# Turning the scan operands of a delta-rule recurrence: two 128x128 transposes and four ScalarE copies in place of eight 64x64 products with the identity

### Which function is being tuned?

```python
def wkv_scan(S0, r, decay, k, v, kk, a):
    def step(S, inp):
        r_t, w_t, k_t, v_t, kk_t, a_t = inp
        sa = jnp.einsum('bhvk,bhk->bhv', S, -kk_t)
        S = (S * w_t[:, :, None, :] + sa[..., None] * (kk_t * a_t)[:, :, None, :]
             + v_t[..., None] * k_t[:, :, None, :])
        return S, jnp.einsum('bhvk,bhk->bhv', S, r_t)
    xs = tuple(jnp.moveaxis(t.astype(jnp.float32), 1, 0) for t in (r, decay, k, v, kk, a))
    S, ys = lax.scan(step, S0.astype(jnp.float32), xs)
    return S.astype(S0.dtype), jnp.moveaxis(ys, 0, 1)
```

### What does the change do?

`turn` makes one transpose for each two head pairs (a block of 128 partitions by 128 elements) instead of four products of 64x64 with the identity. A transpose of the whole block puts both heads' features along the columns and the two pairs' tokens along the partitions, so heads lie in other halves than the later products want; `put_turned` therefore copies four blocks of 64 partitions x 128 elements, where `put` copied one of 128 x 256. The signal is given by the last of the four copies.

```diff
+        def put_turned(kind, i, bank, dst):
+
+            act.wait_ge(mm_of[kind], i + 1)
+            turned_heads = ps[:, bank, 0:PAIRS * C].rearrange("p (a h t) -> p a h t", a=2, h=2)
+            for h, r in enumerate(HALVES):
+                for x, from_r in enumerate(HALVES):
+                    ins = nc.scalar.copy(dst[r, x:PAIRS:2, :], turned_heads[from_r, :, h, :])
+            ins.then_inc(ev[kind], 1)
+
         act.wait_ge(m.first_stored, 32)
         for i in range(2):
-            put("tb", i, 4, btm[i % 3])
-            put("tk", i, 2, ktm[i % 3])
-            put("tv", i, 4, vtm[i % 2])
+            put_turned("tb", i, 4, btm[i % 3])
+            put_turned("tk", i, 2, ktm[i % 3])
+            put_turned("tv", i, 4, vtm[i % 2])
         for i in range(NCH):
             put("rhs", i, 0, rhs)
             put("u", i, 0, uu)
             if i + 2 < NCH:
-                put("tb", i + 2, 4, btm[(i + 2) % 3])
-                put("tk", i + 2, 2, ktm[(i + 2) % 3])
+                put_turned("tb", i + 2, 4, btm[(i + 2) % 3])
+                put_turned("tk", i + 2, 2, ktm[(i + 2) % 3])
...
             if i + 2 < NCH:
-                put("tv", i + 2, 4, vtm[i % 2])
+                put_turned("tv", i + 2, 4, vtm[i % 2])
...
         def turn(kind, bank, src):
-            for j in range(PAIRS):
-                for r in HALVES:
-                    mm = nc.tensor.matmul(ps[r, bank, C * j:C * j + C], src[r, j, :], ident[r, r], start=True, stop=True)
+            for a in range(2):
+                mm = nc.tensor.transpose(ps[:, bank, P * a:P * a + P], src[:, 2 * a:2 * a + 2, :].rearrange("p j t -> p (j t)"), ident)
             mm.then_inc(mm_of[kind], 1)
```

### What does the profiler show before the change?

The page is one execution under the profiler, slowest core; times in us unless marked ns, Lnnn a source line. Parts: engine busy times, 40 slices in busy tenths (PEclk is TensorE's granted clock), DMA queues, the critical chain, the costliest instruction groups (busy, mean ns, idle before and its releaser), DMA issues. The chain is left out here.

```text
span 789.0 us, 16786 instructions; the slowest of 8 cores (771.5 to 789.0 us)
## 1 busy us (share of the span) xinstructions
PE 641.8 (81%) x7359; PEld 551.2 (70%) x7359; DVE 333.9 (42%) x695; ACT 193.1 (24%) x411; POOL 81.8 (10%) x63
## 2 busy tenths in 40 slices
PE   3748899999999617284939789949999888999996
PEld 2318799897998617263828678844475677999996
DVE  0739254566774663353626354335345432000003
ACT  2324453454535101010202112110323221000001
POOL 0014433412131002002011010000000000000000
PEclk9959899999999958787978699979999987999999
DMA  8960302525082556665372640257000199978400
GB/s 236 347 229 1 82 27 63 132 56 113 28 194 79 147 156 205 201 258 135 74 221 54 220 169 4 65 153 291 31 1 1 46 319 364 310 275 294 153 2 29
DMA packets 92516, 113.70 MB, mean 144 GB/s; under 512 B 66230, under 2 KB 73622, under 8 KB 88892
## 3 DMA queue, kind: packets, MB, share of 16 engines
q1 hardware_dynamic: 92444, 112.64, 46.5%
HBM read 99.95 MB, written 12.67 MB: 143 GB/s over the span
## 5 line engine op out<-in xcount | busy, mean ns | idle before, releaser
L912 PE MATMUL ps<-hhi,whi 128*128 128x364 f32 (+1 forms) x288 | 99.0, 344 | 7.9 <-DVE hlo L708 7.9
L912 PE MATMUL ps<-hlo,whi 128*128 128x364 f32 (+1 forms) x288 | 96.2, 334 | 0.0
L912 PE MATMUL ps<-hhi,wlo 128*128 128x364 f32 (+1 forms) x288 | 96.0, 333 | 0.0
L1960 PE MATMUL ps<-h,ff_ring 128*128 128x136 f32 x704 | 87.2, 283 | 3.8 <-DVEq L1925 3.8
L1960 PEld LDWEIGHTS ps<-h,ff_ring 128*128 128x128 f32 x704 | 85.2, 194 | 4.1 <-issue 4.1
L912 PEld LDWEIGHTS ps<-hhi,whi 128*128 128x128 f32 x288 | 55.5, 193 | 13.9 <-issue 13.5
L912 PEld LDWEIGHTS ps<-hlo,whi 128*128 128x128 f32 x288 | 55.5, 193 | 0.2
L912 PEld LDWEIGHTS ps<-hhi,wlo 128*128 128x128 f32 x288 | 55.4, 192 | 0.0
L1931 DVE TENSOR_TENSOR act<-ps,sil 128x136 f32<-128x136 f32 x22 | 6.6, 300 | 113.4 <-PE ps L1960 113.4
L446 POOL TENSOR_TENSOR wlo<-wraw,whi 128x1024 fp32r<-128x1024 f32 x12 | 37.5, 3124 | 137.4 <-ACT whi L505 137.4
L1968 PE MATMUL ps<-act,ff_ring 128*128 128x136 f32 x352 | 44.2, 279 | 0.0
(11 more groups left out here) (284 smaller groups left out, 1127.0 us busy)
## 6 DMA issues: line engine op xcount, KB each, us to landing
late_slab<-in_ada_w SPq DMA_DIRECT2D x16, 1024.0 KB, 9.1
ff_ring<-in_w_gate SPq DMA_DIRECT2D x22, 512.0 KB, 5.8
ff_ring<-in_w_up SPq DMA_DIRECT2D x22, 512.0 KB, 6.8
ff_ring<-in_w_down SPq DMA_DIRECT2D x22, 512.0 KB, 7.9
wraw<-in_w_tiles SPq DMA_DIRECT2D x20, 512.0 KB, 4.3
ops<-scan SPq DMA_DIRECT2D x17, 512.0 KB, 7.3
slab<-in_ada_w SPq DMA_DIRECT2D x8, 1024.0 KB, 21.4
w_out<-in_w_out SPq DMA_DIRECT2D x8, 512.0 KB, 11.4
```

The source lines that it names most:

```text
L912: mm = nc.tensor.matmul(ps[:, 3 * u + c, 0:w], wt[n % W_RING][:, k, :], x[:, k, a:a + w], start=(k == 0 and i == 0), stop=(k == KD - 1 and ...
L1960: mm = nc.tensor.matmul(ps[:, 4 + 2 * x + f % 2, 0:OWN], w[:, P * k:P * k + P], h2[:, k, :], start=(k == 0), stop=(k == KD - 1))
```

### How long did it take before?

| | before |
|---|---|
| median of 3 runs | 791.15 us (790.29 to 860.75) |
| profiled execution: time, span of the slowest core | 790.75 us, 789.0 us |
| spans of the 8 cores | 771.5 to 789.0 us |
| busy TensorE, VectorE, ScalarE, GpSimd | 641.8, 333.9, 193.1, 81.8 us |
| recurrence, between 296 and 515 us of the span | TensorE 161.1, VectorE 90.9, ScalarE 33.6 us busy |
| products with the identity in it (L1284) | 816 matmul records, 34.4 us busy |

### What was expected?

TensorE was taken to bound late chunks, the first late weight slab and VectorE's inversion the early two thirds. About 4 us and 1.5 us saved, some 0.5 us lost, net about 5 us: 786 us, range 780.5 to 791 us.

### What happened to the run time?

The kernel now needs 0.63% less time.

| | before | after |
|---|---|---|
| median | 793.61 us (11 runs) | 789.64 us (11 runs) |
| ratio of the undisturbed runs, 95% interval | | 0.9937 (0.9914 to 0.9961) |
| profiled execution: time, span of the slowest core | 790.75 us, 789.0 us | 789.64 us, 787.8 us |
| spans of the 8 cores | 771.5 to 789.0 us | 770.1 to 787.8 us |

It stands for about 5 us.

The account below looks back on a forecast made before the run.

Parts of the forecast that it names:

- Late chunks: Chunks 10 to 14 of the recurrence: 5 x 0.63 us plus some half-clock time, about 4 us saved.
- Chunks 7 and 8: Recurrence chunks between two of VectorE's inversions: about 1.5 us saved.
- the early chunks: Chunks 0 to 4 of the recurrence: some 0.5 us lost from the l products.
- The size of a turn: TensorE's turn in the recurrence: from 0.47 us to about 0.26 us, 0.63 us saved for three a chunk.
- The stalls: TensorE in late chunks of the recurrence: taken as back to back and setting the pace, with no term for stalls.
- Copies: ScalarE's four copies of a turned operand: 1.07 us, adding 2.1 us a chunk, off the path in late chunks.
- The l product: In chunks 0 to 4, waits for the copied k, about 1 us later, mostly hidden behind VectorE's inversion.

Follow-up runs that it names:

- the second timing: The unaltered change timed again against the kernel before, on the same chip as the kernel with three transposes a turn: ratio 0.9990 (0.9964 to 1.0016).
- two variants of the change with the same TensorE instructions: Against the kernel before: the change with one copy instead of four, ratio 0.9928; the change with k turned and copied ahead of b, ratio 0.9963.

### Why was the prediction right in its number, and where its steps were off?

The forecast was 786 us, in a range of 780.5 to 791 us: about 5 us less than before, mostly by 0.63 us less of TensorE in each late chunk. The first timing gave a ratio of 0.9937, about 5 us, and the second 0.9990, about 1 us, which can't be told from no change. The 789.64 us of the first lie in the range; that it hit the 5 us is partly luck, as the sum was made of other parts. Late chunks were to give about 4 us and gave 3.4 and 4.5 us in two profiled executions, half of it and more from stalls that the forecast didn't have. Chunks 7 and 8 were to give 1.5 us and gave almost nothing, and the early chunks, put at a loss of 0.5 us, lost 1.5 and 2.4 us.

**The main cause.** The gain is made in the last chunks of the recurrence, where TensorE sets the pace: from the rhs copy of chunk 10 (ScalarE's copy of the chunk's right side) to that of chunk 16 the mean core took 51.86 us before and 48.50 and 47.41 us in two executions after. Two things make it. The turns are shorter: five chunks in which TensorE waits for nothing, at 6.91 us instead of 7.21 us, are 1.5 us. The rest, 1.9 to 3.0 us, goes with stalls of TensorE that the profile puts down to nothing it shows, and with the lower clock that followed some of them: the stalls of these chunks fell from 2.5 us a core to 1.6 and 1.1 us, and the time at the lower level from 1.7 us to 0.4 us and to none. One kernel each was run for the two parts. With one transpose of each turn made twice, so that the chunk took 7.23 us, as long as before, and only the stalls were missing, these chunks took 48.39 us and the kernel 0.9970 of before. With two 128x128 products instead of two transposes, these chunks were free of stalls too but took 7.69 us without any wait; together they took 49.87 us and the kernel 1.0027. In the time of the whole kernel the parts are hardly to be told apart: on the chip of the three transposes the change itself took 0.9990.

**The size of a turn: half right.** The forecast put a turn at 0.26 us, from eight transposes in a row that took 1.04 us, and the gain at 0.21 us a turn, 0.63 us a chunk. Two turns take 0.58 us, 0.29 each, and the third 0.37 us; and the group of 64x64 products ahead of a transpose takes 0.56 us instead of 0.47, the one behind it 0.52. The chunk gained 0.30 us, not 0.63. A price read from a long run of one shape leaves out the change of shape at either end. The Trainium skill says on the page "TensorE: Matmul & The Clock Gate", in Part 3 on row and column tiling, that a weight load overlaps running matmuls only when they use other rows of the array. By that, 64-row products on alternating halves can overlap and a 128-row operand cannot; it fits, but no run here isolates it as the cause of the 0.09 us. The page "Perfetto Trace Analysis" of the Trainium skill, section "Transposes", advises transposes over ordinary matmuls for this. The traces agree, with 0.58 against 1.09 us for two turns.

**The stalls: not foreseen.** The forecast took TensorE to be back to back in late chunks, and the sum has no term for stalls. Before the change TensorE waited 10.8 us a core for nothing that the profile shows ("issue"), with the change 3.8 us. The list of TensorE's waits on the slowest core before had them (us in total, times, longest):

```profile
PE ps L1276 <- issue: 8.9, 3, 3.7
PE ps L1284 <- issue: 1.8, 1, 1.8
```

In the kernel before, all eight cores have such a stall, of 1.3 to 3.0 us, at the same place of chunk 11, behind the first 6 of the 32 matmul records of one pair of turns. On the slowest core, timeline (first line) and the windows around it (us, busy time by engine, granted clock, DMA share, GB/s):

```profile
470.42 0.97 PE L1284 MATMUL ps<-con,ops 64*64 64x64 f32 x25 [1.77 <-issue]
```

```profile
466.00:472.00 6.00, 4.23 (x136) 4.09 (x133) 1.69 (x4) 1.49 (x4) 1.19 (x2) 0.96 1.00 418
```

```profile
470.40:475.70 5.30, 5.29 (x98) 4.33 (x98) 1.24 (x3) 1.12 (x3) 0.00 (x0) 0.68 0.36 150
475.70:480.00 4.30, 4.30 (x150) 4.26 (x148) 1.70 (x4) 1.01 (x3) 0.61 (x1) 1.00 0.01 4
```

The stall ends in a stretch in which the DMA engines are all busy (share 1.00, 418 GB/s) with weight slabs. The granted clock is 0.68 on average in the 5.3 us behind it, most of it at the lower level, and a group of products then takes 0.86 us instead of 0.47. So it was on four of the eight cores; on the other four the clock stayed at 1.00. The DMA view of the first of these windows, 466 to 472 us, has one packet on the queue for instructions:

```profile
q8 instruction: 1, 0.02, 1.0%
```

That queue moved 33 packets (0.54 MB) during the recurrence before and 28 (0.46 MB) after. Eight small products leave 32 weight loads and matmuls a turn, two transposes leave 4. So the likely reading is that TensorE waits for its program, which comes by the same DMA engines as the slabs, and that the change has less program to load. Three things in the traces bear it out. In all eight profiled executions the places of the stalls from chunk 5 on lie 124 to 126 matmul records of TensorE apart, or a whole number of such steps. Of the 227 stalls of over 0.5 us in the eight profiled executions, 195 end 0.9 to 1.7 us behind the landing of a 16 KB packet of that queue, where only one in ten of all moments of the recurrence lies so; the one above ends at 470.42 us, 1.32 us behind a packet that landed at 469.10 us. And the change leaves 714 fewer matmul records, 5.7 such steps, and 5 fewer packets. That the packet held TensorE's instructions is still an inference.

That the stalls shrink when the small products go is shown by the totals a core: 10.8 us before and 10.5 us with the small products and four copies, against 2.5 to 3.8 us with the change, with three transposes or with large products, and 6.2 and 7.2 us in two variants of the change with the same TensorE instructions. A single stretch says less, since with another number of instructions the stalls fall on other places: in the late chunks it was 0.10 us with three transposes and 0 with the large products, against 2.40 us with small products and the same copies, but with the large products all eight cores stall 1.7 to 3.5 us in chunk 16 instead.

**Copies: right.** A copy of 64x128 was put at 0.27 us and four at 1.07 us; they took 0.26 and 1.07 us. In late chunks ScalarE idles 0.95 us ahead of the rhs copy: off the path, as forecast.

**The l product: right in size, less of it hidden than said.** The l product, made in chunks 0 to 4 for a later chunk, shares a bank with the turned k. It was to start about 1 us later and mostly to hide behind VectorE's inversion of the diagonal blocks, at a cost of 0.5 us. TensorE waits for the copy of k five times, 6.6 us a core, up to 1.4 us at once. After, chunk 4, timeline:

```profile
388.39 1.07 ACT L1168 COPY ktm<-ps 64x128 f32<-64x128 f32 x4
389.52 0.68 PE L1285 MATMUL ps<-ops 64*64 64x64 f32 x16 [1.43 <-ACT ktm L1168]
```

Chunks 1 to 4 do grow, from 50.2 to 52.7 us. Chunks 5 and 6 give 1.0 us of that back: their stalls without a releaser fell by 2.7 us a core, but the wait for the inverted batch in chunk 6 grew from 9.0 to 13.2 us. With the transposes and one copy, which leaves the heads in the wrong halves and so serves for its time alone, the wait for k is gone, chunks 1 to 4 take 50.0 us, and yet chunks 1 to 6 take 82.65 us against 82.93 and 83.78 us. By these single executions the copies cost 0.3 to 1.1 us there. What they cost the whole kernel stays open: without three of the four it took 0.9928 of before, against 0.9937 and 0.9990 with them, and the small products with four copies took 1.0003 with a mean core 1.2 us longer.

**Chunks 7 and 8: wrong.** Lying between two inversions, they were to give 1.5 us. Chunks 7 to 9 took 32.53 us before, 32.18 and 32.74 us after: the wait for VectorE's inverted batch in them grew from 2.3 to 4.2 and 4.5 us, so what TensorE saved there went into that wait.

**What stays open.** In the mean core the recurrence (chunks 1 to 15) is 2 us shorter in both profiled executions after, but the slowest core sets the time, and the spans of the cores of one execution lie up to 20 us apart. In the mean core of all executions of the second timing that its ratio counts, the change was only 0.6 us shorter than the kernel before. Why the same two kernels differed by 5 us in one timing and 1 us in the other was not settled.

### What carries over to other kernels?

Price a changed instruction between its neighbours and not from a long run of its own kind: the change of shape cost almost half of what the transposes saved. Where an engine stalls at a fixed place of the program while DMA is full, and the profile names no releaser, count its instructions too: replacing 32 records a turn by 4 to 8 took 7 to 8 us of such waits out of the recurrence's 10.8 us a core in three kernels, and 4 to 5 us in two more. Count them over the whole stage, as another number of instructions also moves them. In this stage an outside chain (inversions through DRAM) comes in at fixed points, and only what was saved behind the last of these points was kept.

### What did the runs show of the hardware that was not expected?

- Four ScalarE copies of 64x128 from PSUM took 1.07 us when two of them moved data to the other half of the partitions and the halves alternated, and 0.86 us when each stayed in its half, though a single copy has the same duration in both (0.26 us).
- Stalls of 1.77 to 2.95 us at one place of the program before the change were followed by a granted clock of 0.68 to 0.72 over 5.3 us on four cores; stalls of 1.31 to 2.30 us at the same place on the other four by 1.00. The length of a stall alone doesn't tell which.
- From chunk 5 on, TensorE's stalls without a releaser lie at steps of 124 to 126 of its matmul records, and 195 of the 227 of over 0.5 us in the whole recurrence ended 0.9 to 1.7 us behind the landing of a 16 KB instruction packet.
- Two fp32 products of 128x128 cost more than eight of 64x64 that alternate between the halves of the array: 1.09 against 0.94 us for two turns.
